# The first norm of a two-layer decoder trunk: its place among the modulation loads, the engines that share it, and the order of the first transfers

**Trace summary.** The page is one execution under the profiler, slowest core; times in us unless marked ns, Lnnn a source line. Parts: engine busy times, 40 slices in busy tenths (PEclk is TensorE's granted clock), DMA queues, the critical chain, the costliest instruction groups (busy, mean ns, idle before and its releaser), DMA issues.

```text
span 3176.1 us, 48535 instructions; the slowest of 8 cores (3164.6 to 3176.1 us)
## 1 busy us (share of the span) xinstructions
PE 3011.1 (95%) x17259; PEld 1448.6 (46%) x17572; DVE 1478.8 (47%) x3060; ACT 1146.0 (36%) x1688; POOL 235.8 (7%) x370
## 2 busy tenths in 40 slices
PE   3899999898989999999999999999998999999998
PEld 1344444544555444444444444454454544444443
DVE  2463435474575443444354332356637645231316
ACT  3401015237777541111250101352577764201013
POOL 1000001021000000000000000011210000000000
PEclk9899999899999999999999999999999999999999
DMA  9356255622212443443323523171321144322202
GB/s 208 57 79 107 47 93 130 137 50 41 54 22 54 106 80 60 80 73 67 67 34 67 98 36 53 67 168 47 61 35 48 41 107 74 59 47 34 40 8 106
DMA packets 55977, 225.78 MB, mean 71 GB/s; under 512 B 9728, under 2 KB 16256, under 8 KB 50304
## 3 DMA queue, kind: packets, MB, share of 16 engines
q0 software_dynamic: 37472, 152.80, 29.1%
q1 hardware_dynamic: 18272, 69.87, 6.8%
HBM read 341.86 MB, written 25.17 MB: 116 GB/s over the span
## 4 chain that ended last, share of the span: by engine, by line
PE 88%; DVE 3%; issue 3%; DMA 3%; ACT 2%; DVEq 0%; POOL 0%; ACTq 0%; POOLq 0%; SPq 0%
PE ps L271 78%; PE ps L514 5%; PE ps L531 2%; PE ps L296 1%; ACT arena L653 1%; DMA arena<-ada_w 1%; DMA hs<-hT 1%; PE ps L517 1%; DVE hT L884 1%; DVE arena L884 1%; ACT nT L653 0%; DVE arena L894 0%; DMA arena<-mixw 0%; PE ps L486 0%; PE ps L455 0%
## 5 line engine op out<-in xcount | busy, mean ns | idle before, releaser
L271 PE MATMUL ps<-nT,arena 128*128 128x512 bf16 x7257 | 1643.9, 383 | 44.3 <-ACT nT L653 24.7
L653 ACT ACTIVATE arena<-ps 128x512 f32<-128x512 f32 (+5 forms) x1096 | 775.9, 740 | 1644.7 <-PE ps L271 1498.5
L271 PEld LDWEIGHTS ps<-nT,arena 128*128 128x128 bf16 x7424 | 727.9, 99 | 922.2 <-issue 94.3
L271 PE MATMUL ps<-arena 128*128 128x512 bf16 (+1 forms) x3747 | 803.1, 369 | 5.4 <-DVE hT L884 0.6
L884 DVE TENSOR_TENSOR arena<-arena,ps 128x512 bf16<-128x512 f32 x352 | 242.0, 687 | 848.7 <-PE ps L271 784.6
L271 PEld LDWEIGHTS ps<-arena 128*128 128x128 bf16 (+1 forms) x3840 | 365.6, 98 | 418.6 <-issue 5.2
L894 DVE SCALAR_TENSOR_TENSOR hT<-ps,der,hT 128x512 f32<-128x512 f32 x448 | 333.4, 749 | 318.0 <-PE ps L271 311.2
L531 PEld LDWEIGHTS ps<-hT,arena 128*128 128x128 bf16 x3296 | 160.9, 97 | 112.0 <-issue 6.8
L514 PE MATMUL ps<-arena,hT 128*128 128x512 bf16 x560 | 175.4, 378 | 7.8 <-ACT arena L653 4.7
L531 PE MATMUL ps<-hT,arena 128*128 128x65 bf16 x3296 | 175.1, 194 | 3.0 <-DVE hT L884 1.7
L653 ACT ACTIVATE nT<-arena,modT,der 128x512 bf16<-128x512 f32 x192 | 145.7, 804 | 33.8 <-DVE arena L884 33.1
(11 more groups left out here) (101 smaller groups left out, 1253.2 us busy)
## 6 DMA issues: line engine op xcount, KB each, us to landing
arena<-ffn_w_in POOLq DMA_DIRECT2D x88, 512.0 KB, 6.1
arena<-mixw POOLq DMA_DIRECT2D x80, 512.0 KB, 6.2
arena<-ada_w POOLq DMA_DIRECT2D x72, 512.0 KB, 6.2
arena<-ffn_w_out POOLq DMA_DIRECT2D x8, 2048.0 KB, 19.4
hs<-hT SPq DMA_DIRECT2D x8, 2048.0 KB, 9.7
hT<-hs SPq DMA_DIRECT2D x8, 2048.0 KB, 11.4
hT<-x SPq DMA_DIRECT2D x4, 2048.0 KB, 22.5
arena<-c_rope SPq DMA_DIRECT2D x16, 512.0 KB, 6.6
```

The source lines that it names most:

```text
L271: ins = e.matmul(out, lhsT=lhsT, rhs=rhs, start=(i == 0), stop=(i == len(pairs) - 1))
L653: e.activation(out=out, in_=in_, func=func, **kw).then_inc(*done("act_done", *names))
```

**Starting point.**

| | us |
|---|---|
| median of three runs | 3190.16 (3170.0 to 3401.91) |
| the profiled execution's own time | 3177.77 |
| its span, slowest core | 3176.1 (cores: 3164.6 to 3176.1) |
| PE busy (matmul) | 3011.1, 95% |
| DVE busy | 1478.8, 47% |
| ACT busy | 1146.0, 36% |
| POOL busy | 235.8, 7% |
| chain that ended last | PE 88%, DVE 3%, issue 3%, DMA 3%, ACT 2% |
| gap of PE ahead of block 2 of the first FFN | 5.12, ended by ACT |
| GB/s moved in 20 to 30, 30 to 40, 50 to 60 us | 181, 170, 275 |
| DMA share in the same stretches | 1.05, 1.04, 1.03 |

**Computes.**

```python
def _rmsnorm(x, g):
    x32 = x.astype(jnp.float32)
    y = x32 * lax.rsqrt(jnp.mean(x32 * x32, axis=-1, keepdims=True) + EPS)
    return y.astype(x.dtype) * g

def _modulate(xn, shift, scale):
    return xn * (1.0 + scale) + shift

def _swiglu(x, w_in, w_out):
    a, b = jnp.split(x @ w_in, 2, axis=-1)
    return (jax.nn.silu(a) * b) @ w_out

h = x
for l in range(2):
    mod = (jax.nn.silu(c) @ ada_w[l] + ada_b[l]).reshape(B, 3, 3, 1, D)
    n = _modulate(_rmsnorm(h, norm_g[l, 0]), mod[:, 0, 0], mod[:, 0, 1])
    h = h + 0.5 * mod[:, 0, 2] * _swiglu(n, ffn_w_in[l, 0], ffn_w_out[l, 0])
    n = _modulate(_rmsnorm(h, norm_g[l, 1]), mod[:, 1, 0], mod[:, 1, 1])
    ...
    h = h + mod[:, 1, 2] * (merged @ w_out[l])
    n = _modulate(_rmsnorm(h, norm_g[l, 2]), mod[:, 2, 0], mod[:, 2, 1])
    h = h + 0.5 * mod[:, 2, 2] * _swiglu(n, ffn_w_in[l, 1], ffn_w_out[l, 1])
return _rmsnorm(h, final_g)
```

**Modification.**

`stats((0, 0), 0)` goes up from behind the last modulation step to behind the third, and VectorE's `scaled` of block 0 goes ahead of `mod_end`, with eight buffers of its own (`start_tmp`) in place of three. The modulation of the first norm's blocks is dealt out to ScalarE and VectorE, and two of the eight squares of blocks 1 to 3 go to GpSimd. In the first FFN, TensorE waits for each piece of `nT` instead of the eighth. `root` makes a one-element Ln ahead of its wait, everywhere. The transfer of `crow` goes behind all of x, and its SiLU to the end of the first four chunks; the first `out_weights` and two `ada_w` loads go behind GpSimd's squares. The last block of the output is stored in four pieces and no longer in two. In the names, (0, 0) is layer 0, first norm.

```diff
@@ -181,2 +181,3 @@
         nhalf = sb("nhalf", [128, 1], F32)
+        prime = sb("prime", [128, 1], F32)
         cT = sb("cTs", [128, 8], F32)
@@ -301,3 +302,4 @@
                     sv = weights(*load).rearrange("p (k a f) -> p k a f", k=8, a=2)
-                    on.wait_ge(*point("n", (l, sub), tb, 7))
+                    if (l, i) != (0, 0):
+                        on.wait_ge(*point("n", (l, sub), tb, 7))
                     for ab in range(2):
@@ -305,3 +307,7 @@
                         b = bank(ALLB, *unit)
-                        matmuls(PS(b), [(sv[:, kc, ab, :], N_(kc, tb)) for kc in range(8)], *unit)
+                        for kc in range(8):
+                            if (l, i) == (0, 0):
+                                on.wait_ge(*point("n", (l, sub), tb, kc))
+                            ins = e.matmul(PS(b), lhsT=sv[:, kc, ab, :], rhs=N_(kc, tb), start=(kc == 0), stop=(kc == 7))
+                        ins.then_inc(*done("pe_done", ("filled",) + unit))
                     slots.last[load] = ("filled",) + unit
@@ -625,3 +631,4 @@
                 mod_step(s)
-            stats((0, 0), 0)
+                if s == 2:
+                    stats((0, 0), 0)
             for l in range(2):
@@ -662,2 +669,3 @@
             def root(tag, tb):
+                act(prime[:], epsc[:, 0:1], AF.Ln)
                 on.wait_ge(*point("filled", "rms", tag, tb))
@@ -672,3 +680,3 @@
                     on.wait_ge(*point("ntmp", tag, tb, c))
-                    act(N_(c, tb), tmp_buf(tb, c), AF.Identity, ("n", tag, tb, c),
+                    act(N_(c, tb), tmp_of(tag, tb, c), AF.Identity, ("n", tag, tb, c),
                         bias=modT[l][:, sub * 24 + c:sub * 24 + c + 1], scale=der[l][:, sub, c:c + 1])
@@ -700,6 +708,10 @@
                                 root((l, sub), tb + 1)
-                            else:
-                                modulate((l, sub), tb + 1, range(4 * c - 8, 4 * c - 4))
+                                modulate((l, sub), tb + 1, (0, 1))
+                            elif c == 2:
+                                modulate((l, sub), tb + 1, (3, 4, 6))
                         elif tb == 0 and (l, i) != (0, 0) and c in (1, 2):
                             modulate((l, sub), 3, range(4 * c - 4, 4 * c))
+                    if (l, i) == (0, 0) and k == 4 * FIRST - 1:
+                        on.wait_ge(*point("crow"))
+                        act(scrow[:], crow, AF.Silu, ("scrow",))
                     if tb == 3 and c == 21:
@@ -865,6 +877,4 @@
             squares((0, 0), 0, range(8))
-            on.wait_ge(*point("crow"))
-            act(scrow[:], crow, AF.Silu, ("scrow",))
             root((0, 0), 0)
-            modulate((0, 0), 0, range(8))
+            modulate((0, 0), 0, (0, 2, 4, 6))
             for l in range(2):
@@ -933,3 +943,3 @@
                 for c in cs:
-                    if c not in sq_act(tag):
+                    if c not in sq_act(tag) and c not in sq_pool(tag, tb):
                         on.wait_ge(*h_ready(tag, c, tb))
@@ -944,5 +954,8 @@
                         continue
+                    if (tag, tb) == ((0, 0), 0):
+                        tt(start_tmp(c), H(c, tb), rstd_buf(tb), ALU.mult, ("ntmp", tag, tb, c))
+                        continue
                     if c >= 3:
                         on.wait_ge(*point("n", tag, tb, c - 3))
-                    elif tb:
+                    elif tb and (tag, tb) != ((0, 0), 1):
                         on.wait_ge(*point("n", tag, tb - 1, 5 + c))
@@ -950,2 +963,10 @@
 
+            def modulate(tag, tb, cs):
+                l, sub = tag
+                on.wait_ge(*point("der", l, sub, "n"))
+                for c in cs:
+                    on.wait_ge(*point("ntmp", tag, tb, c))
+                    ts(N_(c, tb), tmp_of(tag, tb, c), der[l][:, sub, c:c + 1], ALU.mult, ("n", tag, tb, c),
+                       s2=modT[l][:, sub * 24 + c:sub * 24 + c + 1], op1=ALU.add)
+
             def behind(tag, tb, fo):
@@ -973,5 +994,10 @@
                             elif c == 1:
-                                scaled((l, sub), tb + 1, range(2))
-                            else:
-                                scaled((l, sub), tb + 1, range(3 * c - 4, 3 * c - 1))
+                                scaled((l, sub), tb + 1, (0, 1, 2))
+                                modulate((l, sub), tb + 1, (2,))
+                                scaled((l, sub), tb + 1, (3,))
+                            elif c == 2:
+                                scaled((l, sub), tb + 1, (4, 5))
+                                modulate((l, sub), tb + 1, (5,))
+                                scaled((l, sub), tb + 1, (6, 7))
+                                modulate((l, sub), tb + 1, (7,))
                         elif tb == 0 and (l, i) != (0, 0) and c < 3:
@@ -1238,5 +1264,5 @@
             squares((0, 0), 0, range(8))
-            mod_end(0, 0, "n")
-            on.wait_ge(*point("scrow"))
             scaled((0, 0), 0, range(8))
+            mod_end(0, 0, "n")
+            modulate((0, 0), 0, (1, 3, 5, 7))
             for l in range(2):
@@ -1264,2 +1290,9 @@
 
+            def squares(tag, tb):
+                for c in sq_pool(tag, tb):
+                    on.wait_ge(*h_ready(tag, c, tb))
+                    on.wait_ge(*sq_free(tag, tb, c))
+                    e.tensor_tensor(out=sq_buf(c), in0=H(c, tb), in1=H(c, tb), op=ALU.mult).then_inc(
+                        *done("pool_done", ("sq", tag, tb, c)))
+
             def mod_next():
@@ -1283,3 +1316,6 @@
                     for c in range(c0, c1):
-                        if part == 0 and c == FIRST or part and c == c0 + 6:
+                        first = (l, i, c) == (0, 0, FIRST)
+                        if first:
+                            squares((0, 0), 1)
+                        elif part == 0 and c == FIRST or part and c == c0 + 6:
                             out_weights(part)
@@ -1287,2 +1323,6 @@
                             mod_next()
+                        if first:
+                            squares((0, 0), 2)
+                            out_weights(part)
+                            squares((0, 0), 3)
                         load(("win", l, i, c), ffn_w_in_d[l, i, c])
@@ -1411,4 +1451,3 @@
                 e.dma_start(out=hv[:, tb, :, :], in_=x_d[tb]).then_inc(*landed(f"x_in{tb}", ("x", tb)))
-                if tb == 0:
-                    e.dma_start(out=crow, in_=crow_d.partition_broadcast(128)).then_inc(*landed("crow_in", ("crow",)))
+            e.dma_start(out=crow, in_=crow_d.partition_broadcast(128)).then_inc(*landed("crow_in", ("crow",)))
             consts = [(tri[:], tri_d), (mneg[:], mneg_d), (fv[:], fv_d), (identb[:], identb_d),
@@ -1472,6 +1511,7 @@
             for tb in range(4):
-                for half in range(2):
-                    on.wait_ge(*point("n", "final", tb, 4 * half + 3))
-                    e.dma_start(out=out_d[tb, :, 4 * half:4 * half + 4, :], in_=hv[:, tb, 4 * half:4 * half + 4, :]).then_inc(
-                        *landed("out_stored", *([("stored",)] if (tb, half) == (3, 1) else [])))
+                ends = (4, 8) if tb < 3 else (2, 4, 6, 8)
+                for c0, c1 in zip((0,) + ends, ends):
+                    on.wait_ge(*point("n", "final", tb, c1 - 1))
+                    e.dma_start(out=out_d[tb, :, c0:c1, :], in_=hv[:, tb, c0:c1, :]).then_inc(
+                        *landed("out_stored", *([("stored",)] if (tb, c1) == (3, 8) else [])))
             on.wait_ge(*point("stored"))
@@ -1497,3 +1537,3 @@
 
-        crow = av(24 * KB, 4 * KB, F32)
+        crow = av(44 * KB, 4 * KB, F32)
         crope = av(64 * KB, 8 * NCMP, F32).rearrange("p (a t) -> p a t", a=2)
@@ -1617,2 +1657,8 @@
 
+        def start_tmp(c):
+            return av((28 + 2 * c) * KB, 2 * KB, F32)
+
+        def tmp_of(tag, tb, c):
+            return start_tmp(c) if (tag, tb) == ((0, 0), 0) else tmp_buf(tb, c)
+
         def chunk_order():
@@ -1634,2 +1680,6 @@
 
+        def sq_pool(tag, tb):
+
+            return (1, 4) if tag == (0, 0) and tb else ()
+
         def sq_free(tag, tb, c):
```

More of the change, by code:

```diff
@@ L1238, in vector_program @@
             squares((0, 0), 0, range(8))
+            scaled((0, 0), 0, range(8))
             mod_end(0, 0, "n")
-            on.wait_ge(*point("scrow"))
-            scaled((0, 0), 0, range(8))
+            modulate((0, 0), 0, (1, 3, 5, 7))
             for l in range(2):
```

**After the run.** The edit saved 0.64% of the run time.

The changed kernel takes 0.9936 of the time of the kernel before, 95% interval 0.9922 to 0.995: about 20 us less (16 to 25) of the 3177.77 us of the profiled execution before. Its median over eight runs is 3152.9 us. Runs of both kernels scatter upward by hundreds of us when a die is clocked down; the ratio leaves those runs out.

The account below looks back on a forecast made before the run. Nearly the whole kernel was taken as bound by TensorE, except the start up to block 3 of the first FFN. The terms 3 + 18 + 1 gave about 22 us saved; the time predicted was 3160 us, range 3140 to 3180.

Parts of the forecast that it names:

- The early first norm: Opening through block 0: first FFN matmul from 54.48 to about 43, but block 0 ends only some 3 us earlier.
- The order of the transfers: Start of the kernel: the transfer of c ahead of the first FFN weights, 512 KB, some 3 us, is gone.
- Blocks 1 to 3: Gaps ahead of these blocks, first FFN: nearly all plus 2 us behind go, 6 us each, 18 in all.
- the way to slower: Blocks 1 to 3: GpSimd's squares delay statistics, queued loads starve chunks from 4 on; 10 us lost a block gives 3200.
- The last store: End of the kernel: the finer last store gives perhaps 1 us.
- The time: Whole kernel: 3160 us, range 3140 to 3180; chance of within 2% 0.96, faster or slower by over 2% 0.02 each.

**Why the prediction was right in direction and off in its largest term.**

**The main cause.** The changed kernel's first FFN ends 17.0 us earlier than before, of about 20 in all, and the largest part of that comes from TensorE's wait by piece in blocks 1 to 3: each matmul waits only for the piece of the normed block that it reads. Where TensorE waited for the eighth piece of the normed block, it stood 5.0 to 5.1 us idle at each block (core 1) and then ran its matmuls partly at the lower clock (granted clock 0.56 in 76 to 82 us). With the first pieces taken as they come, the pauses are 0.5 and 1.1 us. With this wait alone put back to the eighth piece, the first FFN ended 7.0 us later. With the modulation alone put back on ScalarE it ended 2.0 us later, with both put back 9.6. The order of the first transfers is worth 3.4 us of the 17.0.

**The early first norm: right that it pays little; the part that was tried pays nothing.** I forecast that 11 us at the first FFN matmul shrink to 3 at the end of block 0, as x of block 1 lands near 57. The matmul came 12.3 us earlier, x had landed by 56.9, and the matmul behind block 1's statistics came 2.4 us earlier on core 1 and 3.3 in the median of the cores. The 3 us is in part luck: I had these statistics begin at 59.5, at their usual pace. They began at 57.7 and were slow: the eight matmuls took 4.2 us on core 1, where 1.9 is usual, at a mean granted clock of 0.53 behind an idle stretch of 7.46 us. With the statistics of block 0 put back behind the last modulation step and its scaling behind the making of shift and scale, block 1's statistics began within 0.1 us of the changed kernel, took 2.7 us, and the first FFN ended 2.5 us sooner. That run kept the shared modulation of block 0, so it does not show that a still later norm would cost nothing.

**The order of the transfers: right.** The forecast took 3 us from the 512 KB of c. With the row of c and the first weights in their old order, the statistics of block 1 began 3.0 us later. It is the row of c that counts: in a run where the weights went out early and c stayed behind x, x of block 1 had landed by 56.5.

**Blocks 1 to 3: the step that failed, by size.** "Nearly all of the gap and the 2 us behind it" at 6 us a block was 18 in all. On core 1 the three blocks gave 5.0, 5.3 and 4.0, 14.4 together, and the median of the cores is 14.3. The mechanism was right, and this term of the sum was a quarter too large. Three things were left out:
- The two pauses of 0.51 and 1.13 remain, 1.6 us a block, where the forecast left 1. The modulated pieces still come at ScalarE's and VectorE's pace.
- Block 1 has a pause of 1.54 instead of 0.51 on core 1, since GpSimd's squares slow VectorE: the three scalings ahead of the pause took 3.58 us beside them. With the squares given back to VectorE the scalings took 1.89 us, the pause was 0.50, and the first FFN ended 3.9 us earlier. In the run with the statistics of block 0 put back late the squares stayed, but fell beside other instructions: the scalings took 1.89 there too, and the pause was 0.71. I had them only as the way to slower, at several us each; they take 1.0 to 1.5 us and cost through VectorE.
- The granted clock of core 1 after the pauses of block 3 is 0.84 in 104 to 112 us and 0.93 in 112 to 118, so short pauses aren't quite free of it either. In 104 to 118 us it is 0.88 on five cores of the changed kernel and 1.00 on three (4, 5 and 7). On the five, 387.2 us pass from the matmul behind block 3's statistics to the end of the first FFN, on the three 385.5.

The step also lumped three means together. The wait by piece is worth 6.6 to 7.7 us, the sharing 2.6 to 3.7, by the time from block 1's statistics to the end of the first FFN. Counted from the matmul behind these statistics, both together are 10.7 of the 14.3 us, and 3.6 are left (438.2 us before, 434.6 with both undone, on cores 0 to 5). The table load of 1.28 us a block, which now lies ahead of the statistics' end, is one candidate for them; it was not tried by itself, so their cause stays open. The Trainium skill, in "ScalarE: Activation LUTs", section "What ACT_TABLE_LOAD costs", has about 1283 ns for the load, and the trace agrees with 1.28 us.

**The last store: right.** 1 us was forecast, and the stretch from the last statistics to the end shortened by 0.5 to 1.1 us on two cores. VectorE's scaling of the last block begins 3.9 us after the start of these statistics in both kernels (core 0), so it is the store that changed.

**The time.** The sum was 22 us; the terms as measured are 3.3, 14.3 and 0.5 to 1.1, some 18 to 19. The time given, 3160 us, lay 30 below the median of 3190.16 that was at hand, and so promised more than the sum did; the ratio gives 20. The measured 3152.9 lies in the range of 3140 to 3180, but the size that the two medians implied was too large.

**What to carry to other kernels.**

Where a matmul chain reads pieces that another engine makes in turn, wait for each piece at the matmul that reads it: here that was worth more than a second engine for the pieces (7.0 us against 2.0), as it shortened the pause and kept the clock up. Before a stage is moved earlier, look for the transfer that the next stage waits on, and see what releases its issue. And before GpSimd is given elementwise work, look at what VectorE does at the same time: here two of five squares given to GpSimd made the other three slower than all five had been.

**What was not expected of the hardware.**

- GpSimd's squares of 128x512 float32 took 1.03 to 1.54 us. While they ran, three VectorE tensor_tensor took 3.58 us instead of 1.89, also where these read two other tensors. The Trainium skill, in "SBUF — State Buffer", section "Who interferes with whom", says that a VectorE instruction with two SBUF inputs contends with a GpSimd instruction that reads SBUF. The trace agrees, with 3.58 us against 1.89 for three scalings of two tensors, and with 3.58 us for three squares, which have one tensor as both inputs, against 3.10 for five alone.
- On core 1 the granted clock stayed at 1.00 through pauses of 0.51 and 1.13 us in 82 to 104 us, and with TensorE waiting for the last piece it fell to a mean of 0.76 in 90 to 96, with one pause of 3.57 us, which is partly 1.2 GHz and partly 2.4. After 7.46 us of idleness it was 0.53 in 57 to 62. The same two short pauses a block later left it below 1.00 on five cores of eight, so they are not safe, only cheaper:

```profile
57.00:62.00 5.00, 3.94 (x10) 1.28 (x11) 4.08 (x4) 3.55 (x7) 4.00 (x4) 0.53 1.01 349
...
104.00:112.00 8.00, 6.35 (x22) 2.25 (x21) 4.87 (x8) 3.81 (x6) 0.00 (x0) 0.84 0.00 0
112.00:118.00 6.00, 6.00 (x27) 2.64 (x26) 1.38 (x2) 0.60 (x1) 1.12 (x2) 0.93 0.51 87
```
